# A decoder layer's feed-forward: gate and up projections as seven block products, and the down projection in a phase of its own

## The chip, the cores and the metric

The kernel runs on one core of a Trainium2 chip. The metric is the device time of one execution in microseconds. Three runs of the kernel before gave 1814.44, 1815.06 and 1816.88 us; the median is 1815.06 us.

## The reference, cut to what matters

One layer of a hybrid decoder, everything in fp32, over 1024 prompt tokens and 64 sample tokens (8 sequences of 8): RMSNorm, one input projection, a convolution module and a latent attention side by side, one output projection, a residual, then the feed-forward and a gated per-layer embedding:

```python
h = rms_norm(x, lp["norm_ffn"])
x = x + (jax.nn.silu(h @ lp["w_gate"]) * (h @ lp["w_up"])) @ lp["w_down"]
x = x + jax.nn.sigmoid(rms_norm(x, lp["norm_ple"]) @ lp["w_ple_gate"]) * (pe @ lp["w_ple_proj"])
```

The model width is 1024, the feed-forward width 2816 (22 tiles of 128), and there are 1088 tokens.

## The kernel before, in words

Five engines run instruction lists written out by hand, one list each, tied together by counting semaphores; nothing plans or reorders. SyncE (SP) issues nearly all DMAs. Every engine takes its list in order, so an instruction that waits holds all behind it.

**Precision.** Each fp32 operand of a large product is split in two: a high part (ScalarE, ACT, copies it to the float32r type) and a low part (full minus high, on VectorE, DVE, or on GpSimd, POOL). `split_mm` (lines 2001 to 2005) issues three matmuls, high by high, high by low and low by high, into one accumulator. The first two have the same stationary tile.

**Around the change.** The output projection goes token tile by token tile in the order 7, 6, 0, 1, 2, 3, 4, 5, 8 (`OUT_TILES`; its place in this list is a tile's slot; tile 8 holds the 64 sample tokens). After each tile come the residual (L1783), the norm (`nt_act`, `nt_dve_mean`, `nt_pool`, `nt_dve_scale`), a transpose on TensorE (`h_T`, L539), the gain (`gain_h`, L1797), a high part (ACT, L1240) and a low part (POOL, L891). All this for one tile lies beside the projection of the next.

**The feed-forward** is one loop of 11 groups (`GROUPS`). A group takes two feed-forward tiles s. For each, PE makes gate and up (u = 0, 1) in three token blocks of 384, 384 and 320 columns, each over 8 k-tiles: 2 x 3 x 8 `split_mm`, 144 matmuls. ACT takes silu of gate (L1336), DVE multiplies by up (L1907) and splits the product (L1910, L1911). Then come the group's 17 pieces of the down projection (`DOWN_ORDER`): 16 of six 512-column matmuls each, and one for the sample tokens without the split (`halves_mm`, L2015). DVE adds each piece to `x2` (L1919); the pieces use two PSUM banks in turn. The weights of each tile are split too: ACT L1320, L1331; DVE L1892, L1901. Activations stay in SBUF. In the last group DVE also prepares the first tile of the per-layer embedding (`part_h4`, L1939 to L1942), after pieces 12 and 14, and after the last piece it makes the low parts of the second half of `w_ple_gate` (L1930).

Of the kernel before, what the change touches and what calls it, by code (L numbers as in the profile page):

```python
# [18 lines left out]
P = 128  # L19
DM = 1024  # L20
SEQ = 1024
# [34 lines left out]
BLOCKS = [(0, 384), (384, 384), (768, 320)]  # L56
assert sum(n for _, n in BLOCKS) == NTOK
# [16 lines left out]
GATE_AFTER = [1 + max(OUT_TILES.index(t) for t in range(-(-NTOK // P)) if t * P < at + n) for at, n in BLOCKS]  # L74
# [38 lines left out]
def build(nc, A, O):  # L113
    ctx = ExitStack()
    with ctx:
# [8 lines left out]
        ident = sb("ident", [P, P])  # L124
        causal = sb("causal", [P, P])
        self_mask = sb("self_mask", [NS, NS])
        mhalf = sb("mhalf", [P, 4 * NH])
        inv_n = sb("inv_n", [P, 3 + 3 * NH])
        gcol = sb("gcol", [P, NCOL])
# [6 lines left out]
        unit_out = sb("unit_out", [1, 3])  # L136
# [5 lines left out]
        table = sb("table", [1, NSEQ * NPAGE], I32)  # L142
        with nc.sbuf_tensor("wo_hi7", [P, DM], F32R) as wo_hi7:
            pass
        w_uk = sb("w_uk", [P, LC, NH * DN])
        w_uv = sb("w_uv", [P, LC, NH * DV])
        stats = sb("stats", [P, 184])
# [3 lines left out]
        qT_s = sb("qT_s", [DQ, NH, NS])  # L151
        kT_s = sb("kT_s", [DQ, NH, NS])
# [189 lines left out]
        R = Region(w_out_end)  # L342
        w_raw = [R.take_window("w_raw0", 2, KC, P), R.take_window("w_raw1", 2, KC, P)]
# [44 lines left out]
        gate_s = R.take_window("gate_s", NTOK)
        wd_raw = [w[:, :, :].rearrange("p a n -> p (a n)") for w in (w_uk, w_uv)]
        a_s = [glu_s[:, s, :, :].rearrange("p a b -> p (a b)")[:, 0:NS] for s in range(2)]  # L390

        R = Region(shared_end)
        pg_at = [w_out_end, R.at]
        w_pg = [Region(at).take_window(f"w_pg{i}", KC // 2, DM) for i, at in enumerate(pg_at)]
        w_pg_lo_r = [Region(at).take_split(f"w_pg_lo{i}", KC // 2, DM)[1] for i, at in enumerate(pg_at)]
        R.take(KC // 2, DM)
        sg = R.take(DM)
        y_out = [R.take(DM), R.take(DM)]
        assert R.at <= b_keep_end
# [3 lines left out]
        R = Region(b_keep_end)  # L403
        pp_at = R.at
        w_pp = R.take_window("w_pp", PLE // P, DM)
        _, w_pp_lo_r = Region(pp_at).take_split("w_pp_lo", PLE // P, DM)
        w_pp_hi, w_pp_hi_r = R.take_split("w_pp_hi", PLE // P, DM)
# [3 lines left out]
        h4_at = R.at  # L411
        h4_full = R.take_window("h4_full", KC, P)
        _, h4_lo_r = Region(h4_at).take_split("h4_lo", KC, P)
        h4_hi, h4_hi_r = R.take_split("h4_hi", KC, P)
        xn4 = R.take(DM)
        assert R.at <= h_end
# [137 lines left out]
        def M_BANK(i):  # L554

            return 4 if i == 0 else 0
        X_BANK = [0, 4] + [0] * (NT - 2)
# [7 lines left out]
        def _(sp):  # L565
# [106 lines left out]
            def load_wd(g):  # L672
                for s in range(2):
                    sp.dma_start(wd_raw[s], wd_v[:, bass.ds(2 * g + s, 1), :].rearrange("p a n -> p (a n)")).then_inc(s_("wd_loaded"), 16)
# [10 lines left out]
            sp.wait_ge(s_("c_wout_done"), NT)  # L685
            load_gu(1, 1)
            load_wd(0)


            with sp.Fori(0, GROUPS - 1) as g:  # L690
                for s in range(2):

                    sp.wait_ge(s_("up_done"), 6 * g + 3 * s + 2)
                    load_gu(2 * g + s + 2, s)
                sp.wait_ge(s_("dn_done"), DOWNS * g + DOWN_S + 1)
                load_wd(g + 1)
# [6 lines left out]
            sp.wait_ge(s_("w_split"), 2 * GROUPS)  # L703
            sp.dma_start(w_pg[0], pg_v[0]).then_inc(s_("w_pg_loaded0"), 16)
            sp.wait_ge(s_("up_done"), 6 * GROUPS)
            for s in range(2):
                sp.dma_start(p_in[s], pp_v[PLE_TILES[s]]).then_inc(s_(f"p_loaded{s}"), 16)
            sp.dma_start(w_pg[1], pg_v[1]).then_inc(s_("w_pg_loaded1"), 16)
            sp.dma_start(w_pp, A["w_ple_proj"][0].rearrange("(k p) n -> p k n", p=P)).then_inc(s_("w_pg_loaded1"), 16)
            for j, t in enumerate(PLE_TILES):  # L710
                s = j % 2
                if j + 2 < NT:
# [1883 lines left out]
```

## Time and profile before

| | us |
|---|---|
| three runs | 1814.44, 1815.06, 1816.88 |
| profiled execution, first to last instruction (its span) | 1811.5 |
| PE busy | 1742.9 (96%) |
| DVE, ACT, POOL busy | 1033.6, 527.2, 389.2 |
| mean granted TensorE clock | 0.993 |
| feed-forward starts on PE | 889.36 |
| first down piece of the sample tokens, group 0 | 954.20 |
| the same piece, last group | 1668.19 |

The profiled execution has no time of its own beside its span; the span lies 3.6 us under the median of the runs, which holds what is around the first and the last instruction. In a timeline row the first number is the start in us from the span's start, the second the duration in us. Matmuls are pipelined, so the cost of one in a stream is the distance between starts, not its duration. In a row of groups the columns are count, busy us, mean ns of one, and the idle time before it with what ended it.

### The profile page before, as it was taken

Reading aid. Unit: us, or ns where it says so; the run is one execution under the profiler, and the core shown is the slowest. Engines: PE = TensorE matmul, PEld = TensorE weight load, DVE = VectorE, ACT = ScalarE, POOL = GpSimd, SP = SyncE. Lnnn points to the kernel's source line nnn. Section 1 sums busy time; section 2 is a strip of 40 time slices with the busy share of each in tenths; the row PEclk is TensorE's granted clock in tenths of the full one; section 3 lists DMA queues with packets and bytes.
Section 4 is the critical chain, followed back from the end, with each engine's and each line's share of the span. In section 5 each row is a group of like instructions: output and inputs, shape, how many; then the busy total and the mean of one; then the engine's idle time right before and its main releaser. Section 6 shows DMA issues by size and latency. Waiting matters only on the chain.

```text
span 1811.5 us, 27133 instructions
## 1 busy us (share of the span) xinstructions
PE 1742.9 (96%) x10236; PEld 1550.7 (86%) x10236; DVE 1033.6 (57%) x1680; ACT 527.2 (29%) x1042; POOL 389.2 (21%) x262
## 2 busy tenths in 40 slices
PE   7999899999999999899999999999999999999998
PEld 6999786766888888778899899898898998998886
DVE  5475886775888898856533424324334344244544
ACT  5202356554544444634311111111111111111111
POOL 2204594221556565513300000000000000000000
PEclk9999999999999999999999999999999999999999
DMA  6401000001422222120111111111111111112011
GB/s 199 121 5 42 14 1 0 1 26 32 143 62 55 68 68 70 54 82 1 47 47 47 47 46 46 46 46 43 27 46 46 46 46 46 46 70 79 30 42 44
DMA packets 109091, 91.89 MB, mean 51 GB/s; under 512 B 25587, under 2 KB 97808, under 8 KB 108989
## 3 DMA queue, kind: packets, MB, share of 16 engines
q1 hardware_dynamic: 106995, 89.63, 16.5%
q10 hardware_dynamic: 2002, 1.03, 0.2%
q8 instruction: 57, 0.93, 0.2%
q14 instruction: 37, 0.30, 0.1%
HBM read 84.73 MB, written 6.26 MB: 50 GB/s over the span
## 4 chain that ended last, share of the span: by engine, by line
PE 80%; DVE 7%; POOL 4%; ACT 3%; issue 3%; SPq 2%; DMA 1%; ACTq 0%; POOLq 0%; DVEq 0%
PE ps L2003 22%; PE ps L2005 22%; PE ps L2004 22%; POOL stats L762 2%; PE ps L2424 2%; PE ps L2250 1%; PE ps L539 1%; SPq L627 1%; PE ps L2015 1%; DVE arena L1810 1%; PE ps L2207 1%; DVE arena L1433 1%; PE ps L2312 1%; PE ps L2203 1%; PE ps L2209 1%
## 5 line engine op out<-in xcount | busy, mean ns | idle before, releaser
L2003 PE MATMUL ps<-h_hi,w_hi 128*128 128x384 f32 (+1 forms) x1056 | 345.6, 327 | 0.0
L2004 PE MATMUL ps<-h_lo,w_hi 128*128 128x384 f32 (+1 forms) x1056 | 345.4, 327 | 0.0
L2005 PE MATMUL ps<-h_hi,w_lo 128*128 128x384 f32 (+1 forms) x1056 | 345.4, 327 | 0.0
L1907 DVE TENSOR_TENSOR gate_s<-gate_s,ps 128x384 f32<-128x384 f32 (+1 forms) x66 | 35.1, 532 | 337.8 <-PE ps L2005 337.8
L896 POOL TENSOR_TENSOR arena<-arena,mhalf 128x32 f32<-128x32 f32 x32 | 176.4, 5513 | 129.2 <-DVE arena L1814 129.2
L533 POOL TENSOR_TENSOR stats<-stats,mhalf 128x1 f32<-128x1 f32 (+1 forms) x18 | 10.0, 554 | 887.5 <-DVE stats L523 887.5
L1919 DVE TENSOR_TENSOR arena<-arena,ps 128x512 f32<-128x512 f32 x187 | 128.4, 687 | 123.8 <-PE ps L2005 109.6
L2003 PEld LDWEIGHTS ps<-h_hi,w_hi 128*128 128x128 f32 x1056 | 198.5, 188 | 0.5
L2004 PEld LDWEIGHTS ps<-h_lo,w_hi 128*128 128x128 f32 x1056 | 198.5, 188 | 0.5
L2005 PEld LDWEIGHTS ps<-h_hi,w_lo 128*128 128x128 f32 x1056 | 198.5, 188 | 0.0
L2003 PE MATMUL ps<-cw_hi,pT_hi 128*128 128x288 f32 x512 | 161.8, 316 | 9.9 <-DVE pT_lo L1720 5.6
L1433 DVE SCALAR_TENSOR_TENSOR arena<-arena,tapw 128x1024 f32<-128x1024 f32 x120 | 161.7, 1348 | 1.5
L2004 PE MATMUL ps<-cw_lo,pT_hi 128*128 128x288 f32 x512 | 150.8, 294 | 0.0
L2005 PE MATMUL ps<-cw_hi,pT_lo 128*128 128x288 f32 x512 | 150.7, 294 | 0.0
L2003 PE MATMUL ps<-wd_hi,act 128*128 128x512 f32 x352 | 138.5, 393 | 0.3 <-DVE arena L1919 0.3
L1336 ACT ACTIVATE gate_s<-ps 128x384 f32<-128x384 f32 (+1 forms) x66 | 31.2, 474 | 365.2 <-PE ps L2005 365.2
L2004 PE MATMUL ps<-wd_lo,act 128*128 128x512 f32 x352 | 137.4, 390 | 0.0
L2005 PE MATMUL ps<-wd_hi,act 128*128 128x512 f32 x352 | 137.2, 390 | 0.0
L1187 ACT ACTIVATE arena<-ps 128x512 f32<-128x512 f32 x128 | 76.7, 599 | 123.8 <-PE ps L2005 123.7
L2003 PEld LDWEIGHTS ps<-cw_hi,pT_hi 128*128 128x128 f32 x512 | 96.1, 188 | 15.8 <-DVE pT_lo L1720 9.3
L1810 DVE TENSOR_REDUCE arena<-arena 128x8 f32<-128x512 f32 x128 | 86.4, 681 | 23.9 <-ACT arena L1188 23.2
L2004 PEld LDWEIGHTS ps<-cw_lo,pT_hi 128*128 128x128 f32 x512 | 96.3, 188 | 0.6
(341 smaller groups left out, 3555.0 us busy)
## 6 DMA issues: line engine op xcount, KB each, us to landing
arena<-in_cache_ckv SPq DMA_DIRECT2D x128, 128.0 KB, 2.0
w_raw<-in_w_gate SPq DMA_DIRECT2D x22, 512.0 KB, 4.0
w_raw<-in_w_up SPq DMA_DIRECT2D x22, 512.0 KB, 5.2
arena<-in_x_prompt SPq DMA_DIRECT2D x16, 512.0 KB, 5.5
w_uk<-in_w_down SPq DMA_DIRECT2D x11, 512.0 KB, 3.5
w_uv<-in_w_down SPq DMA_DIRECT2D x11, 512.0 KB, 4.2
gw_raw<-in_w_in SPq DMA_DIRECT2D x8, 512.0 KB, 6.1
w_out<-in_w_out SPq DMA_DIRECT2D x1, 4096.0 KB, 13.4
```

The lines of the kernel that those rows point to most:

```text
L762: return nc.gpsimd.tensor_tensor(out, ms, mhalf[0:ms.shape[0], 0:count], ALU.pow)
L896: nc.gpsimd.tensor_tensor(rstd_k[:, 4 * q:4 * q + 4, :], ms_k[:, 4 * q:4 * q + 4, :], mhalf[:, 0:4 * NH].rearrange("p (g h) -> p g h", h=N ...
L1187: nc.scalar.activation(ksq[n % 2].rearrange("p (a n) -> p a n", a=2), ps[:, bank:bank + 2, kc], ACT.Square)
L1336: nc.scalar.activation(gate_s[:, at:at + n], ps[:, 2 * b, 0:n], ACT.Silu).then_inc(s_("silu_ready"), 1)
L1433: ins = nc.vector.scalar_tensor_tensor(y_of(c), glu[:, c, k:k + SEQ], tapw[:, c, k:k + 1], y_of(c), ALU.mult, ALU.add)
L1810: nc.vector.reduce_sum(ms_k[:, g, :], ksq[g % 2].rearrange("p (h d) -> p h d", d=DN), AXX)\
L1907: ch.link(nc.vector.tensor_tensor(gate_s[:, c], gate_s[:, c], ps[:, 2 * b + 1, 0:n], ALU.mult))
L1919: nc.vector.tensor_tensor(d, d, ps[:, 6 + e % 2, :], ALU.add).then_inc(s_("dn_evac"), 1)
L2003: mm(out, left[0], right[0], start=start, stop=False)
L2004: mm(out, left[0], right[1], start=False, stop=False)
L2005: return mm(out, left[1], right[0], start=False, stop=stop)
L2424: last = mm(ps[h, O_BANK, 0:KL + 1], p_tok[:, g, :], pages[s][:, g, :], start=(g < 2), stop=(g >= NPAGE - 1))
```

## The change

The gate and up weights of a feed-forward tile form one matrix A of 2 x 2 blocks (rows gate and up, columns the lower and upper four k-tiles), and the normed tokens one matrix B (k-halves by token halves of 544). The eight block products of A by B become seven, with sums before and after them (U2, U3 and V5 are partial results, C11 and C12 gate, C21 and C22 up):

```
S1=A21+A22  S2=S1-A11  S3=A11-A21  S4=A12-S2     T1=B12-B11  T2=B22-T1  T3=B22-B12  T4=B21-T2
P1=A11 B11  P2=A12 B21  P3=S4 B22  P4=A22 T4  P5=S1 T1  P6=S2 T2  P7=S3 T3
C11=P1+P2   U2=P1+P6   V5=U2+P5   C22=V5+P7   U3=U2+P7   C12=V5+P3   C21=U3+P4
```

A product is 4 k-tiles by 3 splits by 2 column blocks of 272 columns, 24 matmuls. In the loop, both column blocks (two neighbouring PSUM banks) are issued behind each other on each stationary tile; in the first two tiles (written out ahead of the loop) one column block is finished before the other, since the operands become ready in parts. POOL makes the four weight sums, DVE all low parts of weights, the seven results and the two multiplications; the T sums and low parts of B are made once, by DVE and POOL, while PE works on the first two tiles. The activation of each tile goes to DRAM (`act_mid`). When all 22 tiles are done, a second phase of 11 groups reads two tiles of it and of `w_down` back, splits them, and makes the same 17 pieces with eight PSUM banks in turn (two in the last group). The low parts of `w_ple_gate` and `w_ple_proj` move from DVE to POOL. Buffers are laid out anew; three semaphores become one (`side_turned`). Cut to its core:

```diff
-BLOCKS = [(0, 384), (384, 384), (768, 320)]
+TH = NTOK // 2
+TC = TH // 2
+PRODUCTS = ["P1", "P2", "P6", "P5", "P7", "P3", "P4"]
+PRODUCT_BANK = {"P1": 0, "P2": 2, "P6": 4, "P5": 6, "P7": 0, "P3": 2, "P4": 4}
...
 SP
-            sp.wait_ge(s_("c_wout_done"), NT)
+            sp.wait_ge(s_("c_wout_half"), 1)
             load_gu(1, 1)
...
+            with sp.Fori(1, GROUPS - 1) as g:
+                for s in range(2):
+                    sp.wait_ge(s_("a_split"), 2 * NP * g + NP * s + NP)
                     load_gu(2 * g + s + 2, s)
+                    store_act(2 * g + (s - 1), 1 - s)
...
+            load_dn(1, 1)
+            store_act(PAIRS - 1, 1)
+            (w_pg[0], w_pp, p_in)
+            with sp.Fori(0, GROUPS // 2 - 1) as g:
+                for s in range(2):
+                    sp.wait_ge(s_("dn_done"), 2 * DOWNS * g + DOWNS * s + DOWN_S + 1)
+                    load_dn(2 * g + s + 2, s)
+            sp.wait_ge(s_("dn_done"), DOWNS * (GROUPS - 1))
+            (w_pg[1] in two parts)
...
 POOL, at the last tiles of the output projection and behind it
+                if j == NT - 1:
+                    pool.wait_ge(s_("m_xn"), NT)
+                    weight_sums(0, 32, 0, None)
+                    low_b("B21A")
                 nt_pool(pool, "c", j, P, 0)
-                if j >= 2:
-                    low_h(j - 2)
+            low_b("B21B"); sum_b("T3A")
             nt_pool(pool, "c", NT, NS, 0)
+            last_sum(0, 0, FIRST_A(0, "A12")); sum_b("T4A"); sum_b("T3B1"); sum_b("T4B1")
+            low_b("T1A"); low_b("T1B"); weight_sums(1, 32, 1, FIRST_A(0, "S3")); last_sum(...)
+            with pool.Fori(1, GROUPS) as g:
+                for s in range(2): weight_sums(...); last_sum(...)
+            low_pg_part(1, 0, 0); low_pg_part(2, 0, 2); low_pg(3, w_pp_lo_r, w_pp, w_pp_hi)
             for j, t in enumerate(PLE_TILES):
                 nt_pool(pool, "c", NT + j + 1, rows_of(t), 0)
+                if j == 0:
+                    low_pg_part(4, 1, 0)
+                    low_pg_part(5, 1, 2)
...
 DVE, behind the loop over the tiles of the output projection
+            sum_b("T1A"); first_low(0, "A11"); first_low(0, "A12"); first_low(0, "S2"); sum_b("T2A")
+            residual(NT - 1); gain_h(NT - 2); first_low(1, "A11"); (scale of slot 8)
+            sum_b("T1B1"); sum_b("T2B1"); first_low(1, "A12"); low_b("B22A"); gain_h(NT - 1)
+            sum_b("T1B2"); sum_b("T2B2"); sum_b("T3B2"); sum_b("T4B2"); first_low(0, "S4")
+            low_b("B22B"); low_b("T2A"); low_b("T2B"); first_low(0, "S1")
+            (C11 of both tiles, U2); first_low(0, "S3"); low_b("T3A"); low_b("T3B"); first_low(0, "A22")
+            (V5); low_b("T4A"); low_b("T4B")
...
+            def pair_dve(g, s, last):
+                low_a(..., "A22", s); low_next(1)
+                done("P2"); result(act_v[s][:, 0:TH], 2, U2[s]); low_next(2)
+                done("P6"); result(U2[s], 4, U2[s]);             low_next(3)
+                done("P5"); result(V5, 6, U2[s]);                low_next(4)
+                done("P7"); result(act_v[s][:, TH:NTOK], 0, V5); result(U2[s], 0, U2[s]); low_next(5)
+                done("P3"); result(V5, 2, V5);                   low_next(6); times_22(...)
+                done("P4"); result(U2[s], 4, U2[s]);             times_21(...)
+            def down_dve(g, s, end):
                 for e in range(DOWNS):
+                    if not end and e in (5, 8, 11, 14):
+                        low_dn(g + 1, 1 - s, (e - 5) // 3)
...
 PE
+            first(0, "P1", 0); first(0, "P2", 6); first(1, "P1", 2)
+            h_T(NT - 1)
+            first(1, "P2", 0); first(0, "P3", 2); first(0, "P6", 4); first(0, "P5", 6)
+            first(0, "P7", 0); first(0, "P4", 4); first(1, "P6", 6); first(1, "P5", 2)
+            first(1, "P7", 0); first(1, "P3", 6); first(1, "P4", 4)
+            def product(g, s, i):
+                pe.wait_ge(s_("a_split"), 2 * NP * g + (NP * s + i + 1))
+                for k in range(KH):
+                    for left, right in ((A_hi[a][1], B_hi[b][1]), (A_hi[a][1], B_lo[b]), (A_lo[a], B_hi[b][1])):
+                        for c in range(2):
+                            last = mm(ps[:, bank + c, 0:TC], left[:, k, :], right[:, k, c * TC:(c + 1) * TC], ...)
+                last.then_inc(s_("prod_done"), 1)
+            def down(g, s, start, end):
+                pe.wait_ge(s_("a_split"), 4 * g + (NP * PAIRS + 4))
+                for e in range(DOWNS):
+                    bank = 6 + e % 2 if end else dn_bank(e, s)
```

## Rows read from the trace of the kernel before

**Rows 1.** The page's busy us, share of the span and instruction counts.
```profile
PE 1742.9 (96%) x10236; PEld 1550.7 (86%) x10236; DVE 1033.6 (57%) x1680; ACT 527.2 (29%) x1042; POOL 389.2 (21%) x262
```

**Rows 2.** Gate/up stretch: us; busy of PE, PEld, DVE, ACT, POOL; clock; DMA.
```profile
960.50:1007.80 47.30, 47.30 (x287) 47.10 (x286) 15.36 (x22) 6.78 (x9) 0.00 (x0) 1.00 0.17 45
```

**Rows 3.** Chain of waits in order of time: groups 0 and 9.
```profile
954.20 1.87 PE ps L2015 x8
...
1595.80 1.87 PE ps L2015 x8
```

**Rows 4.** Timeline of PE, gate/up: 12 steps of 384 columns, then 320.
```profile
999.83 0.34 PE L2003 MATMUL ps<-h_hi,w_hi 128*128 128x384 f32 x1
1000.00 0.34 PE L2004 MATMUL ps<-h_lo,w_hi 128*128 128x384 f32 x1
...
1001.91 0.31 PE L2003 MATMUL ps<-h_hi,w_hi 128*128 128x320 f32 x1
```

**Rows 5.** The same, first and last of 22 steps of 320 columns.
```profile
930.65 0.31 PE L2003 MATMUL ps<-h_hi,w_hi 128*128 128x320 f32 x1
...
933.88 0.31 PE L2004 MATMUL ps<-h_lo,w_hi 128*128 128x320 f32 x1
```

**Rows 6.** Timeline of PE, 18 steps of 256 columns; then 13 steps of 288.
```profile
21.82 0.28 PE L2005 MATMUL ps<-hA_hi,gw_lo 128*128 128x256 f32 x1
...
23.92 0.28 PE L2005 MATMUL ps<-hA_hi,gw_lo 128*128 128x256 f32 x1
514.85 0.29 PE L2004 MATMUL ps<-cw_lo,pT_hi 128*128 128x288 f32 x1
...
516.56 0.29 PE L2005 MATMUL ps<-cw_hi,pT_lo 128*128 128x288 f32 x1
```

**Rows 7.** Groups by line: weight loads of the second matmul of `split_mm`.
```profile
L2004 PEld LDWEIGHTS ps<-h_lo,w_hi 128*128 128x128 f32 x1056 | 198.5, 188 | 0.5
```

**Rows 8.** Timeline of PE: the PSUM bank changes between these two.
```profile
882.24 0.39 PE L2010 MATMUL ps<-wo_lo,m_hi 128*128 128x512 f32 x1
882.47 0.40 PE L2009 MATMUL ps<-wo_hi,m_hi 128*128 128x512 f32 x1
```

**Rows 9.** Elementwise prices, groups by form: DVE, ACT, POOL.
```profile
L1942 DVE TENSOR_TENSOR h_lo<-h_full,h_hi 128x512 fp32r<-128x512 f32 x16 | 11.1, 692 | 0.6
L1320 ACT ACTIVATE w_hi<-w_raw 128x2048 fp32r<-128x2048 f32 x21 | 40.3, 1917 | 62.3 <-PE ps L2005 62.3
L891 POOL TENSOR_TENSOR h_lo<-h_full,h_hi 128x512 fp32r<-128x512 f32 x1 | 1.3, 1298 | 2.2 <-ACT h_hi L1240 2.2
```

**Rows 10.** DMA issues: KB each, median us to landing.
```profile
w_pg<-in_w_ple_gate SPq DMA_DIRECT2D x2, 2048.0 KB, 7.7
```

**Rows 11.** Timeline: DVE and POOL, three DVE instructions alone, two beside a POOL one.
```profile
75.34 3.92 DVE L1433 SCALAR_TENSOR_TENSOR arena<-arena,tapw 128x1024 f32<-128x1024 f32 x3
152.28 3.38 DVE L1433 SCALAR_TENSOR_TENSOR arena<-arena,tapw 128x1024 f32<-128x1024 f32 x2
152.46 2.13 POOL L805 TENSOR_TENSOR arena<-glu_s,tapw 128x496 f32<-128x496 f32 x1 [3.75 <-DVE arena L1445]
178.44 1.19 POOL L805 TENSOR_TENSOR arena<-glu_s,tapw 128x496 f32<-128x496 f32 x1 [2.14 <-DVE arena L1445]
```

**Rows 12.** Timeline around the start of the feed-forward.
```profile
884.10 0.74 DVE L528 TENSOR_SCALAR arena<-arena,stats 128x1024 f32<-128x1024 f32 x1
887.01 2.29 DVE L1884 TENSOR_TENSOR w_lo<-w_raw,w_hi 128x2048 fp32r<-128x2048 f32 x1 [2.17 <-ACT w_hi L1308]
889.22 2.47 DVE L1783 TENSOR_TENSOR arena<-ps,arena 64x1024 f32<-64x1024 f32 x2
888.00 3.56 POOL L891 TENSOR_TENSOR h_lo<-h_full,h_hi 128x1024 fp32r<-128x1024 f32 x1 [4.38 <-ACT h_hi L1240]
895.55 2.41 POOL L891 TENSOR_TENSOR h_lo<-h_full,h_hi 128x1024 fp32r<-128x1024 f32 x1 [1.87 <-ACT h_hi L1240]
889.36 0.45 PE L2003 MATMUL ps<-h_hi,w_hi 128*128 128x384 f32 x1
```

More of the change, by code:

```diff
@@ L400, in build @@
+        SLOT = [OUT_TILES.index(t) for t in range(NT)]
         R = Region(s_low_end)
@@ new lines, in product_half, with first @@
+            def product_half(name, bank, c):
+                a, b, w = LEFT[name], RIGHT[name], slice(c * TC, (c + 1) * TC)
+                for k in range(KH):
+                    last = split_mm(ps[:, bank + c, 0:TC], (A_hi[a][1][:, k, :], A_lo[a][:, k, :]), (B_hi[b][1][:, k, w], B_lo[b][:, k, w]),
+                                    start=k == 0, stop=k == KH - 1)
+                return last
+            def first(n, name, bank):
+                b = RIGHT[name]
+                pe.wait_ge(s_("a_split"), FIRST_A(n, LEFT[name]))
+                for c, part in enumerate("AB"):
+                    low = "low " + b + part
+                    if low in B_POOL:
+                        pe.wait_ge(s_("b_pool"), 1 + B_POOL.index(low))
+                    else:
+                        pe.wait_ge(s_("b_dve"), 1 + B_DVE.index(low))
+                    last = product_half(name, bank, c)
+                last.then_inc(s_("prod_done"), 1)
@@ new lines, in _ @@
+            first(0, "P1", 0)
+            pe.wait_ge(s_("x2_ready"), NT - 1)
+            first(0, "P2", 6)
+            pe.wait_ge(s_("x2_ready"), NT)
+            first(1, "P1", 2)
+            h_T(NT - 1)
+            pe.wait_ge(s_("p1_copied"), 1)
+            first(1, "P2", 0)
+            pe.wait_ge(s_("p1_copied"), 2)
+            first(0, "P3", 2)
+            pe.wait_ge(s_("c_hT"), NT)
+            first(0, "P6", 4)
+            pe.wait_ge(s_("c_done"), FIRST_C(0, "C11"))
+            first(0, "P5", 6)
@@ new lines, in _ @@
+            pe.wait_ge(s_("c_done"), FIRST_C(1, "C11"))
+            first(0, "P7", 0)
+            pe.wait_ge(s_("c_done"), FIRST_C(0, "U2"))
+            first(0, "P4", 4)
+            pe.wait_ge(s_("c_done"), FIRST_C(0, "V5"))
+            first(1, "P6", 6)
+            pe.wait_ge(s_("c_done"), FIRST_C(0, "C12"))
+            first(1, "P5", 2)
+            pe.wait_ge(s_("c_done"), FIRST_C(0, "U3"))
+            first(1, "P7", 0)
+            pe.wait_ge(s_("c_done"), FIRST_C(1, "U2"))
+            first(1, "P3", 6)
@@ new lines, in _ @@
+            pe.wait_ge(s_("c_done"), FIRST_C(0, "C21"))
+            first(1, "P4", 4)
+            def product(g, s, i):
+                name = PRODUCTS[i]
+                pe.wait_ge(s_("a_split"), 2 * NP * g + (NP * s + i + 1))
+                a, b, bank = LEFT[name], RIGHT[name], PRODUCT_BANK[name]
+                for k in range(KH):
+                    for left, right in ((A_hi[a][1], B_hi[b][1]), (A_hi[a][1], B_lo[b]), (A_lo[a], B_hi[b][1])):
+                        for c in range(2):
+                            last = mm(ps[:, bank + c, 0:TC], left[:, k, :], right[:, k, c * TC:(c + 1) * TC],
+                                      start=k == 0 and right is B_hi[b][1] and left is A_hi[a][1], stop=k == KH - 1 and left is A_lo[a])
+                last.then_inc(s_("prod_done"), 1)
@@ L2516, in p_T @@
                 last.then_inc(s_("ppT_done"), 1)
-            group(0, True, False)
-            with pe.Fori(1, GROUPS - 1) as g:
-                group(g, False, False)
-            group(GROUPS - 1, False, True)
+            down(0, 0, True, False)
+            down(1, 1, False, False)
+            with pe.Fori(1, GROUPS // 2) as g:
+                for s in range(2):
+                    down(2 * g + s, s, False, False)
+            down(GROUPS - 1, 0, False, True)
             for j, t in enumerate(PLE_TILES):
```

783 lines of the change are left out of this document (583 added, 200 removed).

## The prediction, made before the changed kernel ran

> **What bounds the kernel now.** The page comes first: PE is busy 96% of the span [rows 1]. The table of stretches shows 100% for PE in a gate/up stretch of a group, with DVE at a third [rows 2]. The chain of waits in order of time returns every group to the same PE instruction: nine periods between 954.20 and 1595.80, 71.29 us each [rows 3]. So in the feed-forward only PE's own work counts, and a matmul costs the distance between starts. Twelve steps of 384 columns take 1001.91 - 999.83 = 2.08 us, 0.1733 each [rows 4]; 22 steps of 320 take 3.23 us, 0.1468 each [rows 5]. Both are columns/2.4 GHz plus 13 ns.
>
> **The products.** Before, a feed-forward tile costs 48 x (2 x 0.1733 + 0.1468) = 23.69 us, 22 tiles 521.1 us. After, it costs 7 x 24 = 168 matmuls of 272 columns, a width that the trace does not have. The neighbours are 256 columns at 2.10/18 = 0.1167 us and 288 at 1.71/13 = 0.1315 us [rows 6]: 10 and 11.5 ns above columns/2.4. Between them 272 costs 0.1241 us, and 168 of them 20.85 us; 22 tiles 458.7 us. That removes **62.4 us**. The ends are 0.1167 (removes 89.8 us) and 0.1315 (removes 35.1 us); with the 13.3 ns of the wider ones it is 0.1267 (removes 52.9 us). I take the middle of the neighbours.
>
> I expect nothing from the same stationary tile standing under two column blocks. Before, the first two matmuls of a `split_mm` already share theirs, the second has a weight load of its own all the same [rows 7], and the step between the two is 0.17 us like the others [rows 4]. Nor does the change of bank after each matmul cost: a step across one takes 0.23 us at 512 columns [rows 8], where 512/2.4 GHz is 0.213. It could cost up to what lies above 0.213, 0.017 us, and this end I keep for a rival.
>
> **The other engines in the loop.** Per tile DVE makes 7 low parts of 512 columns, 7 results and 2 multiplications of 544. At 0.69 us per 512 [rows 9] that is 4.8 + 6.6 = 11.4 us of 20.85. ACT's 7 high parts and 3 pieces of 544 make 5216 columns at 1.92 us per 2048, 4.9 us; POOL's four sums 5.2 us [rows 9]. Every hand-over has room: P3 needs C11, which P2 lets go three products earlier (9 us); P4 needs U2 (9 us); the next tile's P1 needs U3, two products after P7 (6 us), its P2 needs C12 (3 us), its P6 needs C21 (6 us). Weights are loaded two tiles ahead and land in 8 us even at 2 MB [rows 10]. The down phase is the down part of each group in a row: 71.29 - 47.38 = 23.91 us, as before, with DVE at 17 x 0.69 + 4.9 = 16.6 us. The stores of activations lie beside PE. So these cost nothing.
>
> **POOL and DVE exclude each other.** This is what I expect to eat half of the gain. Three DVE instructions with both inputs in SBUF take 3.92 us alone, 1.31 each. With one POOL tensor_tensor between them, two take 3.38 us instead of 2.6, and the POOL one 2.13 us instead of the 1.19 it needs alone [rows 11]: 1.28 + 1.1 + 1.28 is 3.4 without any overlap. At 888.00 POOL waits for the end of DVE's 2048-column one at 889.30 and then takes its 2.41 us (3.56 in all), while DVE's next ones, which read PSUM, go on beside it, 2.47 us for two [rows 12]. The Trainium skill ("SBUF — State Buffer", section "SBUF: two separate sides") states this as an exclusive lock held for a whole instruction; by that rule, the trace agrees, and it is the rule that speaks against this change. It matters in three places.
>
> *Start.* From 884.1 [rows 12] to the second half of P4 of the first tile these come in dependent order. DVE with SBUF inputs: two sums and eight low parts of 1088 columns (10 x 1.2), sums of 832 and 256 (3.3), nine low parts of 512 (5.5), two scalings and a copy (1.8): 22.6 us. POOL, at 2.41 us per 1024 [rows 12]: five of 1088 (12.5), two of 832 (3.9), four weight sums (4.9), two small powers (1): 22.3 us. DVE from PSUM: residual 2.4, gains 1.9, four results 2.6, together 6.9 us. If all excludes, it ends at 884.1 + 51.8 = 935.9; if the PSUM part is fully hidden beside POOL, at 929.0. PE without a stall wants that operand at 889.4 + 17 x 12 x 0.1241 + 0.6 = 915.3 [rows 12]. So PE stalls 14 to 21 us over the first two tiles; I take **18**. Without exclusion, DVE alone (29.5 us) ends at 913.6, and the stall is near 0, the lower end. It begins early, at P1 and P2 of the second tile, since DVE's low parts stand behind POOL's sums.
>
> *First down groups.* The low parts for group 0 end about 1 us behind the last product (DVE has 4 low parts on top of its results): **1**. In group 0 POOL makes low parts of 2048 columns of the embedding weights, each about 4.7 us (twice the 2.41 of [rows 12]), while DVE's four low parts for group 1 must get between. Two of them wait for about a whole POOL instruction. DVE's slack is 23.9 - 16.6 = 7.3 us, and the waits come late in the group: **3**, ends 0 and 6.
>
> *Last group.* Two more such POOL instructions start when ACT has split the second half of `w_ple_gate`, which stands behind the transposes after piece 11, some 20 us into the group. That is where DVE makes the first half of the embedding's operand (after piece 12), a copy and a low part from SBUF, and here only two banks are in turn, so the next pieces wait for it. FIFO order gives two waits of 4.7 us: 9 us; one wait 4.7; I take **8**. Before, DVE did this work itself behind the last piece, hidden under the first half of the embedding's matmuls, so nothing comes back.
>
> **Sum.** -62.4 + 18 + 1 + 3 + 8 = -32.4 us. The span goes from 1811.5 to 1779.1; with the 3.6 us between span and median before, **1782.7 us**.
>
> **Rivals.**
> 1. *The exclusion costs little* (order of grants lets both get through, or the stalls overlap): the stalls are 5 us instead of 30, 1758 us. For it: POOL is idle between its instructions, and the estimate treats every instruction as in the way. Against it: [rows 11], both sides lose. Chance 0.2.
> 2. *A stationary tile used twice costs its overhead once*: of each two steps one is 0.1133 us, 1848 x 0.0108 = 20 us less than forecast, 1763 us. Against it: [rows 4, 7]. Chance 0.07.
> 3. *The loop itself is bound by DVE and POOL*: 11.4 + 5.2 = 16.6 us even if all excludes, below 20.85, so a missed hand-over is needed, such as C12 for the next P2 with its 3 us; one POOL sum (1.2 us) a tile in the way makes 22 x 1.2 = 26 us, 1809 us. Chance 0.08.
> 4. *Slower:* each matmul pays for the change of bank. With stalls of 30 us the kernel stands even at (62.4 - 30)/3696 = 8.8 ns more a matmul, a step of 0.1329 us. At the full 17 ns of [rows 8] it is 3696 x 0.017 = 63 us, 1846 us. For it: no stream before changes bank after every matmul. Against it: the streams of [rows 8] change after every second one and show no longer step there. Chance 0.04.
>
> A rule of the same skill ("TensorE: Matmul & The Clock Gate", section "Back-to-back issue gap") gives an isolated step of columns/2.4 plus 2.5 ns, by which the estimate for 272 columns would be 0.1158 us and the sum 31 us lower. The rows of 384 columns show 13 ns instead, so the rows decide.
>
> **How the numbers follow.** Forecast 0.61, rivals 0.2, 0.07, 0.08, 0.04. The forecast's own range is 1766 (stalls 13) to 1799 (step 0.1267 and stalls 37). The range takes in rival 1 and 2 and ends short of rival 3: 1753 to 1803. A difference of 0.2% (3.6 us) is about what a measurement of this kernel can tell from none. Faster: 0.94 (all but rival 4 and the tails of 3); within 0.2%: 0.02; slower: 0.04.
>
> **What would show it.** Right: starts of 272-column matmuls 0.124 us apart and a tile every 20.9 us in the steady loop; PE gaps before the second tile's P1 and P2 and the first tile's P3, P7, P4, summing to some 18 us, each released by DVE, whose own waits there coincide with POOL instructions; POOL sums of 1.2 us stretched to 2 or more; gaps of PE before down group 1 and in the last down group's pieces 14 to 16. Wrong: a step off 0.124 by over 2 ns (7 us per 2 ns), stalls at the start under 10 us, or PE gaps in the steady loop.

## The result, and the profile after

The changed kernel took 1799.61 us (median of 4 runs, 1797.08 to 1802.92), the kernel before on the same chip 1815.46: a ratio of 0.9916, 95% interval 0.9903 to 0.9928. It is 15.9 us faster; the forecast was 32.4 us faster, 1782.7 us. The time lies in the range that was given, and the direction and the mechanism hold; the gain is a little under half of what was worked out. A second set of the same kernel gave 1797.17 us and 0.9917 (0.9891 to 0.9944).

The page of the changed kernel (profiled execution, span 1799.7 us), beside [rows 1]:

```profile
PE 1703.7 (95%) x10764; PEld 1504.1 (84%) x10764; DVE 1226.0 (68%) x1825; ACT 615.6 (34%) x1179; POOL 543.2 (30%) x356
```

PE's busy time fell by 39 us, and the span by 12 us only. The table of stretches (us; busy of PE, PEld, DVE, ACT, POOL; clock; DMA) says where PE stood idle: the transition to the feed-forward, the steady loop, the first down groups, and the last one. The second row answers to [rows 2].

```profile
890.00:960.00 70.00, 56.65 (x377) 53.60 (x376) 67.37 (x64) 27.24 (x41) 37.47 (x19) 0.88 0.19 54
960.00:1380.00 420.00, 420.00 (x3353) 420.00 (x3353) 248.28 (x318) 125.71 (x197) 103.08 (x76) 1.00 0.26 79
1380.00:1430.00 50.00, 46.76 (x200) 35.30 (x199) 36.73 (x42) 13.18 (x8) 15.71 (x3) 0.97 0.39 144
1640.00:1680.00 40.00, 32.14 (x140) 24.70 (x139) 23.61 (x28) 8.61 (x9) 9.75 (x3) 0.87 0.01 4
```

The chain of waits in order of time has one piece in place of the nine periods of [rows 3] (start, length, what, matmuls):

```profile
960.49 418.09 PE ps L2996 x3336
```

418.09/3336 = 0.1253 us a step, 21.06 us a tile, and nothing is waited for in it. PE's waits outside it, from 840 to 1770 us (waiting group, what ended the wait: us in total, times, longest):

```profile
PE ps L2472 <- issue: 9.4, 2, 6.7
PE ps L2472 <- DVE arena L2392: 7.9, 1, 7.9
PE ps L2472 <- DVE F_B_r L650: 3.8, 4, 2.3
PE ps L2472 <- DVE wd_lo L2334: 3.2, 2, 2.5
PE ps L596 <- DVE arena L2081: 2.3, 2, 1.2
```

The longest wait at the start is put down to "issue". The timelines show what it was; DVE and POOL around it:

```profile
905.19 4.50 DVE L653 TENSOR_TENSOR A_lo<-w_raw,A_hi 128x512 fp32r<-128x512 f32 x1 [0.36 <-ACT A_hi L656]
905.44 1.27 POOL L1033 TENSOR_TENSOR w_raw<-w_raw,s2t 128x512 f32<-128x512 f32 x1
906.66 2.48 POOL L646 TENSOR_TENSOR F_B<-F_B,T_late 128x1088 f32<-128x1088 f32 x1
909.80 0.56 PE L2472 MATMUL ps<-B_hi,A_hi 128*128 128x272 f32 x1 [6.67 <-issue]
922.21 0.36 PE L2472 MATMUL ps<-B_late,S_hi 128*128 128x272 f32 x1 [2.73 <-issue]
```

A low part of 512 columns (0.69 us alone, [rows 9]) was held up by two POOL instructions one after the other, took 4.50 us, and 0.11 us behind its end P1 of the second tile began. The second wait under "issue", before P3 of the first tile, ends 0.10 us behind a low part of VectorE too (921.43 to 922.11). Is POOL's own lateness the cause, since VectorE and PE use its results? From 888 to 960 us VectorE's waits (7.8 us in all) are for PE and ACT, none for POOL, and PE's waits end with a low part of VectorE. VectorE is late by the length of its rows. The last down group shows the same thing at 9 and 7 times the price:

```profile
1648.26 9.20 POOL L1102 TENSOR_TENSOR w_pg_lo<-w_pg,w_pg_hi 128x2048 fp32r<-128x2048 f32 x2 [11.68 <-ACT w_pg_hi L1647]
1649.20 3.91 DVE L2410 CAST h_hi<-h_full 128x512 fp32r<-128x512 f32 x1
1653.15 4.87 DVE L2412 TENSOR_TENSOR h_full_r<-h_full,h_hi 128x512 fp32r<-128x512 f32 x1
1659.85 0.43 DVE L2410 CAST h_hi<-h_full 128x512 fp32r<-128x512 f32 x1
1660.31 0.69 DVE L2412 TENSOR_TENSOR h_full_r<-h_full,h_hi 128x512 fp32r<-128x512 f32 x1
```

The same two instructions take 0.43 and 0.69 us once POOL is done.

**The stages.** Five starts cut each trace: M1 the transposes near 786 us, M2 the last full tile's transposes before the feed-forward (888.50 before, 896.05 after), M3 the first down matmul, M4 the first matmul on `w_pg_hi`, and the end. An ordinary table, worked out from starts in the timelines:

```
kernel              0-M1   M1-M2  M2-M3  M3-M4  M4-end  M1-M4
before              785.7  102.8    -      -    135.4   890.4
before, again       786.5  102.8    -      -    135.4   890.4
changed             790.7  105.3  486.2  281.3  136.0   872.9
changed, again      788.9  105.4  486.4  278.7  136.0   870.4
narrow POOL sums    789.2  105.4  476.6  278.3  136.1   860.4
last parts on DVE   789.6  105.4  485.0  269.1  135.6   859.6
column blocks one
 after the other    786.2  105.4  486.8  278.7  136.0   870.9
more POOL in loop   788.8  105.4  494.1  279.3  136.5   878.8
sums on DVE         786.8  105.4  479.4  278.8  135.6   863.6
 + B11 low parts    789.7  102.9  479.1  280.6  135.6   862.6
 + embedding parts  790.5  102.9  479.1  268.7  135.6   850.7
 + other order      788.7  102.9  479.4  268.5  135.6   850.8
256 columns         787.0  105.4  463.1  281.6  136.0   850.1
288 columns         783.8  106.9  509.5  279.0  136.0   895.4
```

### The profile page after: what moved, and what is told of

The parts are those of the page before. It is cut to its first block, busy times and chain, and to the rows that moved or that the text cites. A ratio compares the mean times of both kernels' runs of the same rounds, so it can differ in the third digit from the quotient of the medians.

```text
span 1799.7 us, 28941 instructions
## 1 busy us (share of the span) xinstructions
PE 1703.7 (95%) x10764; PEld 1504.1 (84%) x10764; DVE 1226.0 (68%) x1825; ACT 615.6 (34%) x1179; POOL 543.2 (30%) x356
## 3 DMA queue, kind: packets, MB, share of 16 engines
q1 hardware_dynamic: 112995, 114.14, 20.3%
## 4 chain that ended last, share of the span: by engine, by line
PE 74%; DVE 11%; POOL 4%; ACT 3%; issue 3%; SPq 3%; DMA 1%; ACTq 0%; POOLq 0%; DVEq 0%
PE ps L2996 23%; PE ps L2472 13%; PE ps L2474 12%; PE ps L2473 12%; POOL stats L897 2%; PE ps L2893 2%; PE ps L2719 1%; SPq L734 1%; DVE arena L2139 1%; PE ps L2676 1%; PE ps L596 1%; PE ps L2484 1%; DVE arena L1744 1%; PE ps L2781 1%; PE ps L2672 1%
## 5 line engine op out<-in xcount | busy, mean ns | idle before, releaser
L2472 PE MATMUL ps<-wd_hi,a_hi 128*128 128x512 f32 x352 | 140.9, 400 | 11.1 <-DVE arena L2392 7.9
L2473 PE MATMUL ps<-wd_lo,a_hi 128*128 128x512 f32 x352 | 139.3, 396 | 0.0
L2139 DVE TENSOR_REDUCE arena<-arena 128x8 f32<-128x512 f32 x128 | 86.4, 680 | 23.9 <-ACT arena L1384 23.1
L2996 PE MATMUL ps<-T_hi,S_lo 128*128 128x272 f32 x480 | 99.5, 289 | 0.0
L2996 PE MATMUL ps<-T_hi,S_hi 128*128 128x272 f32 x480 | 99.4, 288 | 0.0
L2996 PE MATMUL ps<-F_B_r,S_hi 128*128 128x272 f32 x480 | 99.4, 288 | 0.0
L2472 PEld LDWEIGHTS ps<-wd_hi,a_hi 128*128 128x128 f32 x352 | 67.0, 190 | 36.4 <-DVE arena L2392 9.2
L2474 PEld LDWEIGHTS ps<-cw_hi,pT_lo 128*128 128x128 f32 x512 | 96.0, 188 | 0.0
L1033 POOL TENSOR_TENSOR s3t<-w_raw 128x512 f32<-128x512 f32 x22 | 29.7, 1351 | 165.2 <-DVE S_lo L653 164.4
L1930 DVE TENSOR_REDUCE stats<-ps 128x1 f32<-128x896 f32 (+4 forms) x64 | 48.4, 757 | 45.7 <-PE ps L2680 45.7
L2473 PEld LDWEIGHTS ps<-wd_lo,a_hi 128*128 128x128 f32 x352 | 67.1, 191 | 14.7
```

The lines of the kernel that those rows point to most:

```text
L1930: nc.vector.tensor_reduce(nmax_of(g, k), s_view(g, k)[:, 0:(unit_of(g, k)[2] + 1) * P], AXX, ALU.max, negate=True)\
L2139: nc.vector.reduce_sum(ms_k[:, g, :], ksq[g % 2].rearrange("p (h d) -> p h d", d=DN), AXX)\
L2472: mm(out, left[0], right[0], start=start, stop=False)
L2473: mm(out, left[0], right[1], start=False, stop=False)
L2474: return mm(out, left[1], right[0], start=False, stop=stop)
L2996: last = mm(ps[:, bank + c, 0:TC], left[:, k, :], right[:, k, c * TC:(c + 1) * TC], start=k == 0 and right is B_hi[b][1] and left is A_hi[ ...
```

## The experiments

Theory A: a GpSimd instruction and a VectorE instruction whose inputs are all in SBUF keep each other out for their whole length, and PE waits for what VectorE has late through it. Theory B: VectorE has too much work, or in the wrong order. The ratios are against the kernel before on the same chip; where a ratio stands there are four times of the kernel, elsewhere one. The chips differ: the kernel before has medians of 1813.97 to 1816.84 us on three of them.

**Both kernels again**, unedited, 1814.03 us (one run) and 1797.17 us.

> The kernel before, word for word, to see what one execution differs from the next in the stretch that both kernels share (up to 784 us). Theory D (the 5.0 us by which the changed kernel was late at 784 us, with a granted clock of 0.77 at 300 to 310 us, are the luck of one execution): this copy, or the copy of the changed kernel beside it, moves by several us at the same marker, and the dip in the clock is seen in either kernel or in neither. Theory E (the change does it, though no instruction of that stretch is changed): before stands at 785.7 again and after at 790.7 again.

> The changed kernel, word for word. Theory D: at the marker that stood at 790.7 us it stands 2 to 5 us earlier, the whole kernel is 1795 to 1800. Theory E: 790.7 again, with the same dip in the clock at 300 to 310 us.

Neither theory holds in full. Up to M1 the instructions of the two kernels are the same but for the numbers of semaphores and the places of buffers, and both traces of before stand at 785.7 and 786.5, the two of the changed kernel at 790.7 and 788.9. But of the other kernels below, all with that same stretch, the one with the blocks one after the other stands at 786.2, that with the sums on VectorE at 786.8, that with 288 columns at 783.8. So M1 moves by up to 7 us from trace to trace, and 5.0 us of this profiled execution's distance to the forecast is such a shift. One place of it is seen in the stretch 290 to 310 us of the two copies, before and then changed:

```profile
290.00:310.00 20.00, 19.17 (x99) 14.05 (x98) 9.41 (x15) 11.25 (x25) 3.63 (x2) 0.91 0.00 1
```
```profile
290.00:310.00 20.00, 19.38 (x87) 13.89 (x87) 8.13 (x12) 9.76 (x22) 2.36 (x1) 0.83 0.00 1
```

In the same 20 us PE gets through 12 fewer matmuls, at a granted clock of 0.83 against 0.91. From 280 to 290 us the clock is 0.83 to 0.88 in seven of the twelve traces of changed kernels, which stand at 788.8 to 790.7 at M1, and 1.00 in the other five (783.8 to 788.7) and in both of before. Whether the change makes the lower clock likelier there is open, and so is what else decides; the later stages are therefore compared from M1 on.

**POOL's sums narrow.**

```diff
-                b_sum(nc.gpsimd, name).then_inc(s_("b_pool"), 1)
+                b_sum(nc.gpsimd, name, 16).then_inc(s_("b_pool"), 1)   # 16 columns of each of the 4 rows
```

> GpSimd's four sums T3A, T4A, T3B1 and T4B1 at the start of the feed-forward are made 16 columns wide instead of 272 or 208 for each of 4 rows (what they leave out is not computed); about 10.6 us of GpSimd's time go, no instruction of VectorE. Theory A (VectorE's and GpSimd's elementwise instructions keep each other out, and the start waits for that): VectorE's stretched rows between 885 and 925 (2.9 to 4.5 us each) come back towards 1.3 us, the start stall of 13 us falls to 6 or less, 6 to 10 us off the changed kernel's 1799.6. Theory B (VectorE's own work at the start is too much, or its order is wrong): VectorE's own durations don't change, the stall stays within 2 us of 13, the kernel within 2 us of 1799.6.

1788.81 us, ratio 0.9865 (0.9848 to 0.9881), 8.4 us below the changed kernel on the same chip. M2 to M3 falls from 486.4 to 476.6 us, and no other stage moves. No VectorE instruction was touched, yet its rows came back: the low part that took 4.50 us takes 2.06, with POOL's sum between at 0.77:

```profile
901.57 2.06 DVE L653 TENSOR_TENSOR A_lo<-w_raw,A_hi 128x512 fp32r<-128x512 f32 x1 [0.37 <-ACT A_hi L656]
901.80 1.27 POOL L1033 TENSOR_TENSOR w_raw<-w_raw,s2t 128x512 f32<-128x512 f32 x1
903.03 0.77 POOL L646 TENSOR_TENSOR F_B<-F_B,T_late 128x64 f32<-128x64 f32 x1
```

Theory A is shown here, theory B (nothing changes) is out. PE stands idle for 7.5 us of 890 to 960, where it is 15.0 in the changed kernel's copy; 6 or less was expected. VectorE's own amount keeps the rest, as the following runs show.

**The last low parts back on VectorE.**

```diff
-                if j == 0:
-                    low_pg_part(4, 1, 0)
-                    low_pg_part(5, 1, 2)
...
+            for n, k in ((4, 0), (5, 2)):
+                dve.wait_ge(s_("w_high"), len(W_ORDER) + n)
+                nc.vector.tensor_tensor(w_pg_lo_r[1][:, k:k + 2, :], w_pg[1][:, k:k + 2, :], w_pg_hi[1][:, k:k + 2, :], ALU.subtract).then_inc(s_("w_low_dve"), 1)
```

> The low parts of the last two pieces of w_pg go from GpSimd, beside the last down group, back to VectorE after the last eviction, as in the kernel before. Theory A (exclusion): the cast that took 3.91 us and the low part that took 4.87 us take 0.4 to 0.7 again, TensorE's wait of 7.86 us before the per-layer embedding falls below 1.5, and the lower clock of 0.50 to 0.68 behind it goes as well: 8 to 10 us off 1799.6, or 1790 to 1792. Theory B (VectorE is late at the end by its own work): two more instructions on VectorE make the wait longer, 1800 or above. If only the wait and not the clock comes back: 1793.

1785.06 us, ratio 0.9836 (0.9819 to 0.9852): 12.1 us below the changed kernel, 2 more than expected. By the stages M3 to M4 falls by 9.5 us (0.55 of it a shorter wait before the second down group) and M2 to M3 by 1.4. VectorE has two more instructions there and is through sooner, since they take 4.49 us for both where POOL took 9.20, and stand behind what PE waits for:

```profile
1644.52 0.43 DVE L2407 CAST h_hi<-h_full 128x512 fp32r<-128x512 f32 x1
1644.99 0.69 DVE L2409 TENSOR_TENSOR h_full_r<-h_full,h_hi 128x512 fp32r<-128x512 f32 x1
...
1650.13 4.49 DVE L2435 TENSOR_TENSOR w_pg_lo<-w_pg,w_pg_hi 128x2048 fp32r<-128x2048 f32 x2
```

The clock is part of it. The stretches of 5 us after the wait in the changed kernel's copy, and then the one that answers here:

```profile
1650.00:1655.00 5.00, 0.17 (x1) 0.18 (x2) 5.00 (x3) 0.00 (x0) 3.62 (x1) 0.65 0.00 0
1655.00:1660.00 5.00, 5.00 (x15) 3.98 (x16) 3.26 (x6) 0.00 (x0) 0.00 (x0) 0.66 0.00 0
1660.00:1665.00 5.00, 5.00 (x23) 4.01 (x22) 1.96 (x5) 2.43 (x3) 0.55 (x1) 1.00 0.01 3
```
```profile
1650.00:1655.00 5.00, 5.00 (x23) 4.02 (x22) 4.93 (x4) 2.43 (x3) 0.00 (x0) 1.00 0.01 3
```

Behind the wait PE gets 15 matmuls through in 5 us instead of 23, at a granted clock of 0.66: for most of the stretch at 1.2 GHz, the lower of its two levels, and not at 2.4. That is (23 - 15) x 0.23 = 1.8 us on top of the 7.9 us of the wait. The last group, from the sample piece before it to M4, takes 42.5 us in the copy and 33.2 here: 9.3 us.

**The column blocks one after the other.**

```diff
-                for k in range(KH):
-                    for left, right in (...):
-                        for c in range(2):
+                for c in range(2):
+                    for k in range(KH):
+                        for left, right in (...):
```

> In the loop over the feed-forward's tiles each product finishes one column block (12 matmuls of 272 columns) before the other; in the changed kernel the two blocks alternate on each stationary tile. Nothing else differs. If alternating on one stationary tile brings nothing (the prediction's sum): a step stays at 0.1253 us, the kernel within 3 us of the changed one's 1797 to 1800. If it saves part of a weight load (the second rival): 3360 steps of the loop by more than 0.001 us each, 3.4 us and more slower than the changed kernel. If the alternation costs (two PSUM banks instead of one): faster by as much.

1795.48 us, ratio 0.9883 (0.9867 to 0.9900). The step from 980 to 1340 us is 360.14/2871 = 0.1254 us, against 360.14/2874 = 0.1253 in the changed kernel's copy, and M1 to M4 is 870.9 against 870.4. What it has less stands before M1. Two column blocks on one stationary tile bring nothing and cost nothing: the second rival and the fourth are both out.

**The sums on VectorE**, and **B11's low parts on VectorE**. The first moves T3, T4 and the low parts of T1 from POOL's list to VectorE's, the second also these:

```diff
-                if j == NT - 3:
-                    pool.wait_ge(s_("m_xn"), NT - 2)
-                    low_b("B11A")
-                if j == NT - 2:
-                    low_b("B11B")
...
+                if j in (NT - 3, NT - 2):
+                    low_b("B11A" if j == NT - 3 else "B11B")
```

> GpSimd's share of the start (the sums T3 and T4 of both column halves and the two low parts of T1, 15.8 us on GpSimd in 885 to 965) goes to VectorE, where the same shapes take 1.28 us each: about 7.5 us more on VectorE, 15.8 us less on GpSimd. Theory A (the two keep each other out, so what counts is their sum): the start stall of 13 us of idle TensorE falls by 4 to 8 us, the kernel is 5 to 10 us faster than the changed one. Theory B (VectorE's own amount of work sets the start): 7.5 us more work on the busy engine, 3 to 7 us slower than the changed one.

> As the kernel of the sums on VectorE, and the low parts of B11 in the last tiles of the out projection (2.53 us each on GpSimd, where a VectorE row of 0.48 us took 2.5) on VectorE too, behind the instruction that they held up. Theory A: TensorE's waits of 2.3 us in all before 886 go, 2 to 3 us less than the kernel of the sums alone. Theory B: they stay, since VectorE has 1.28 us more to do in each of the two places; 0 to 1 us more.

1787.76 us, 0.9850 (0.9828 to 0.9872), and 1790.04 us, 0.9854 (0.9837 to 0.9870). The first gives 7.0 us in M2 to M3 with more work on the engine that PE waits for: theory A again. The second gives the 2.5 us that it should in M1 to M2, and PE's wait on L2081 is gone; the timed runs do not show it (the intervals overlap, M1 stands 2.9 us later in its trace, and M3 to M4 is 1.8 us longer, nearly all of it at the wait before the second down group: 1.94 us instead of 1.63, and a granted clock of 0.77 instead of 1.00 in the 5 us behind it). The scaling that POOL held up, in the changed kernel and here:

```profile
863.90 2.54 POOL L650 TENSOR_TENSOR B_lo<-F_B,B_hi 128x1088 fp32r<-128x1088 f32 x1
864.19 2.54 DVE L2080 TENSOR_SCALAR arena<-arena,stats 128x512 f32<-128x512 f32 x1
```
```profile
863.24 0.48 DVE L2063 TENSOR_SCALAR arena<-arena,stats 128x512 f32<-128x512 f32 x1
864.70 1.28 DVE L650 TENSOR_TENSOR B_lo<-F_B,B_hi 128x1088 fp32r<-128x1088 f32 x1
```

**The embedding's low parts on VectorE too.** Three in the second down group, two behind the last eviction:

```diff
+                    if type(g) is int and g == 1 and e in (1, 3, 15):
+                        low_pg(1 + (1, 3, 15).index(e), 0, 2 * (e == 3))
```

> As the kernel before it in this list, and the low parts of w_pg and w_pp on VectorE: three in the second down group, where the pipe has eight banks of slack, two after the last eviction. Theory A: the wait before the second down group (2.5 us) and before the per-layer embedding (7.9 us, with the lower clock behind it) go, 12 to 14 us less than the kernel with B11 on VectorE alone; in all 1773 to 1780, less than both kernels. Theory B: 1795 or more.

1776.39 us, ratio 0.9779 (0.9763 to 0.9796): the fastest of those that compute everything, 40 us below the kernel before (0.0221 x 1815), and below the changed kernel by 21 us (medians of two chips), 25 (by the ratios), and 22.2 and 19.7 (M1 to M4 of its two traces). M3 to M4 falls by 11.9 us against the kernel with B11's parts alone, as expected. The engine that makes the low parts is twice as fast at it: 2.28 us for 2048 columns against POOL's 4.60.

**Another order at the start**, on top of that one: A11's and A12's low parts and the last residual go first.

```diff
-            sum_b("T1A")
             first_low(0, "A11")
             first_low(0, "A12")
-            first_low(0, "S2")
-            summed("T1A")
-            sum_b("T2A")
-
             residual(NT - 1)
+            sum_b("T1A")
```

> As the kernel with all low parts on VectorE (1776.4), but at the start the low parts of A11 and A12 and the last residual go ahead of the sum T1A, S2 and T2A behind them. Theory B' (what is left of the start stall is VectorE's amount of work, nearly without a gap from 888 to 940): P1 starts 1.3 us earlier, TensorE waits as much longer behind it, within 1 us of 1776.4. Rival (the order is what is left): the stall of 8.5 us shrinks by 2 or more, 1774 or less.

1777.59 us, 0.9787 (0.9771 to 0.9804), M1 to M4 850.8 against 850.7 us: nothing, as theory B' has it. What is left at the start is the amount of VectorE's work; its timeline has hardly a gap from 888 to 940 us.

**More POOL work in the loop.** S3 is made seven times a tile.

```diff
+                if type(n) is not int:
+                    for _ in range(6):
+                        ch.link(nc.gpsimd.tensor_tensor(s3t, A_raw[s]["A11"], A_raw[s]["A21"], ALU.subtract))
```

> In the loop GpSimd makes the sum S3 seven times instead of once per tile (the same value each time): its rows grow from 5.2 to about 12.7 us of a tile of 21.06 us. VectorE has 12.4 us a tile, 7.0 of them between tiles in SBUF alone (7 low parts, 2 multiplications) and 5.4 on PSUM. If GpSimd and VectorE run freely beside each other: no change, 21.06 us a tile. If only VectorE's SBUF instructions and GpSimd's keep each other out: 12.7 + 7.0 = 19.7 us of 21.06, which just fits; a tile of 21.1 to 22.5, the kernel up to 30 us slower, PSUM results at 0.71 us each as before. If all VectorE instructions are kept out: 12.7 + 12.4 = 25.1 us a tile, 80 us slower, and the results' rows stretch too.

1805.97 us (one run; the kernel before 1815.97 beside it). POOL is busy 287 of 420 us in the loop, where it was 103, and PE does not wait between 964 and 1380: 415.93/3300 = 0.1260 us a step. The stretch M2 to M3 is 7.7 us longer: one wait of 4.8 us at the loop's exit, and steps 0.7 ns longer. The groups from 1000 to 1360 us, of the changed kernel and then of this one, show who is kept out:

```profile
L2251 DVE TENSOR_TENSOR U<-ps,U 128x544 f32<-128x544 f32 x51 | 36.5, 717 | 26.3 <-PE ps L2996 26.3
L653 DVE TENSOR_TENSOR A_lo<-w_raw,A_hi 128x512 fp32r<-128x512 f32 x51 | 35.0, 686 | 23.4 <-ACT A_hi L656 23.4
```
```profile
L2258 DVE TENSOR_TENSOR U<-ps,U 128x544 f32<-128x544 f32 x51 | 36.6, 718 | 20.4 <-PE ps L3003 20.4
L653 DVE TENSOR_TENSOR A_lo<-w_raw,A_hi 128x512 fp32r<-128x512 f32 x51 | 76.6, 1528 | 0.0
```

The low part from SBUF goes from 686 to 1528 ns, the result that reads PSUM stays at 717. Of the three cases expected, it is the second, and the loop has room for 7.5 us more of POOL a tile. The Trainium skill ("SBUF — State Buffer", section "SBUF: two separate sides") names an exclusive lock between these two engines; the rows agree, and show that an instruction with one operand in PSUM is not held.

**Other widths in the loop.** 256 columns of each 272 (the rest left out), and 288 with the second block 16 columns early:

```diff
-                            last = mm(ps[:, bank + c, 0:TC], left[:, k, :], right[:, k, c * TC:(c + 1) * TC],
+                            last = mm(ps[:, bank + c, 0:256], left[:, k, :], right[:, k, c * TC:c * TC + 256],
```

> The changed kernel with 256 of each 272 columns in the loop's matmuls (the other 16 are left out, so its results are incomplete). The forecast's 0.1241 us for 272 columns was drawn between 0.1167 at 256 and 0.1315 at 288; 0.1253 was measured. If the point lies off that line because of its size alone: 0.1167 here, as before's gate. If these products cost more than the older matmuls of any size (their operands or their place): about 0.1179. 3360 steps of the loop, so the kernel is 25 to 29 us faster than the changed one, if VectorE (12.4 us of 19.7 a tile) still keeps up.

> The same with 288 columns in each of the loop's matmuls (the second block starts 16 columns early, so its results are wrong columns). By size alone: 0.1315 us a step; by the place of the products: about 0.1327. 20 to 25 us slower than the changed kernel.

1774.94 and 1816.98 us, one run each, with the kernel before at 1824.44 beside them. Each chain from 960 to 1340 us is one piece, 256 columns and then 288:

```profile
959.98 380.08 PE ps L2996 x3214
```
```profile
959.99 380.07 PE ps L2996 x2865
```

0.1183 and 0.1327 us a step, 1.6 and 1.2 ns above [rows 6]; M2 to M3 is 23.3 us shorter (25 to 29 was expected) and 23.1 longer than in the changed kernel's copy. So 272 columns, at 0.1253, lie on the line between their neighbours as the forecast drew it. (Matmul records can be missing, so the counts are good to some tenths of a per cent; the start of the loop at 960.3 and its end at 1381.4 give 421.1/3360 = 0.1253 without counting records.)

Do the products' matmuls cost more than older ones of the same size, as the second case of the expectation has it? Hardly: [rows 6] are short stretches at the fast end of their kind. The trace of before has longer ones, here first and last start of 46 steps of 256 columns and of 23 steps of 288:

```profile
75.10 0.28 PE L2004 MATMUL ps<-hA_lo,gw_hi 128*128 128x256 f32 x1
80.52 0.28 PE L2005 MATMUL ps<-hA_hi,gw_lo 128*128 128x256 f32 x1
158.50 0.30 PE L2003 MATMUL ps<-wl_hi,hA_hi 128*128 128x288 f32 x1
161.55 0.29 PE L2005 MATMUL ps<-wl_hi,hA_lo 128*128 128x288 f32 x1
```

These are 5.42/46 = 0.1178 and 3.05/23 = 0.1326 us, and over all unbroken streams of ten steps and more the means are 0.1174 (159 steps) and 0.1324 (1551 steps). Their middle is 0.1249. What is left to 0.1253 is 0.4 ns, and at 256 and 288 columns 0.9 and 0.3 ns; whether operands or their places cause that is open. It is not the alternation, by the run of the column blocks.

## Why the prediction was right in kind and wrong in size

Against its own span the forecast was 1779.1, and 1799.7 came: 20.6 us more. The step that failed is the price of a stall: the prediction counted a stall as idle time alone and put the lower clock behind it at nothing, without a reason. Its stalls, 18 + 1 + 3 + 8 = 30 us, came to 24.5 us of idle time (13.4, 0.7, 2.5 and 7.9) but cost 35.3. Beside it the step of the products was mis-sized (0.1241 us, 0.1253 measured), and two terms were missing. In the order of the sum:

- **What bounds the kernel; the other engines in the loop.** Right. 20 tiles run without a wait, and the third rival is out with room to spare.
- **The products, -62.4.** Mis-sized by 3696 x 0.0012 = **4.4 us**: the term is -58.0. The interpolation was sound, its anchors were not: they were 18 and 13 steps from the fast end, and the longer streams of the same trace give 0.1249. The second and the fourth rival, a saving or a cost in each step by the alternation, are out.
- **The start, +18.** P1 began at 896.9, and the first two tiles took until 960.3: 63.4 us for 336 x 0.1253 + 0.7 = 42.8 of work, so 20.6, **2.6 us** more. That the two numbers lie close is in part luck: 13.4 of the 20.6 are idle, 4.6 less than forecast, and of the other 7.2 some 5 are the clock, 0.88 over the stretch (about 50 matmuls at 0.227 us instead of 0.125). PE waited before P1 of the second tile (6.7 us) and P3, P7 and P4 of the first (3.4, 0.4 and 2.7), as forecast and each until a low part of VectorE was done, but not before P2 of the second tile. By the runs 9.8 us go when POOL's sums are narrow, and 7.0 when they move to VectorE.
- **Before the start, 0.** A step that was missing. The low parts of B11 on POOL beside the last tiles of the out projection were not weighed at all; they hold VectorE's scalings, and PE waits 1.1 us twice for them: **2.5 us**.
- **First down groups, +1 and +3.** The waits are 0.7 and 2.5 us. The first ends with a low part of the down weights at its own price (1.22 us). In front of the second, two of them took 3.90 and 3.81 us. Behind it the clock fell in this trace, and in the copy it did not; the second wait's end, and then 1410 to 1415 us of this trace and of the copy:

```profile
1409.33 0.50 PE L2472 MATMUL ps<-wd_hi,a_hi 128*128 128x512 f32 x1 [2.52 <-DVE wd_lo L2334]
1410.00:1415.00 5.00, 5.00 (x17) 3.93 (x16) 1.85 (x3) 2.82 (x2) 3.77 (x1) 0.66 0.00 0
1410.00:1415.00 5.00, 5.00 (x24) 4.14 (x23) 2.71 (x4) 1.06 (x1) 1.68 (x1) 1.00 0.00 0
```

  From M3 to the second group's sample piece it is 45.3 us here, 43.2 in the copy, and 41.0 in the kernel with all low parts on VectorE, which has the first wait too. So the two cost 5.0 us in this trace (0.7 + 4.3), **1.0 us** more than forecast, and 2.9 in the copy.
- **The down phase, 0.** The groups come every 24.135 us instead of 23.91, by 8 periods from 1427.57 to 1620.65: 11 x 0.22 = **2.4 us** that nothing in the prediction had. The periods alternate between 23.94 to 23.96 us, nearly the forecast, and 24.28 to 24.36 (last section).
- **Last group, +8.** The wait is 7.9 us. From the sample piece before it to M4 it is 43.0 us here, 42.5 in the copy and 33.2 in the two kernels without the wait (the last parts on VectorE, and all low parts there): with the lower clock behind it, it cost 9.7 us in this trace, **1.7 us** more than forecast, and 9.3 in the copy.
- The rest is the first 790 us (**5.0**, the shift of M1) and 0.7 behind M4.

4.4 + 2.6 + 2.5 + 1.0 + 2.4 + 1.7 + 5.0 + 0.7 = 20.3 of the 20.6 us. In the timed medians, 16.5 us short, the shift weighs less than in this trace. Rival 1, that the exclusion costs little (stalls of 5 us), is refuted: the stalls cost 35.3 us, and moving POOL's share to VectorE takes 20 to 22 us off M1 to M4, although VectorE then has more work. One sum of the prediction is off without weight for the forecast: 1.28 + 1.1 + 1.28 is 3.7, not 3.4, so the 3.38 us of [rows 11] leave room for 0.3 us of overlap.

## What to carry to other kernels

Work given to GpSimd "because it is idle" is charged to VectorE whenever both sides work from SBUF: it holds VectorE for its whole length, at twice the time that VectorE would need, so move it only into stretches where VectorE is idle, or reads PSUM. Follow such a clash to every place where a long instruction stands beside a short one on the path, not only to the largest. And where a stream of thousands of matmuls carries the sum, one nanosecond of its step is a term of its own: read it from the longest streams that the trace has, not from a short one, keep a margin, and add the clock to the price of each stall of several us.

## What was not expected of the hardware

- Behind most of PE's waits the granted clock was lower: 0.50 from 910 to 915 (after 6.7 us), 0.57 from 925 to 930 (after 2.7 us and another 0.7), 0.66 from 1655 to 1660 in the copy (after 7.9 us); 0.93 to 1.00 in the next stretch. The length of the wait alone does not decide it: the clock stayed at 1.00 after 2.3 us at 941, and before the second down group it fell after 2.5 us in this trace and 1.9 in the kernel with B11's parts on VectorE, but not after 2.0 in the copy.
- The step of 512-column matmuls in the down phase alternates from group to group: 0.2279 us where the activation's low part stands in `a_lo`, 0.2314 where it stands in `T_late_r` (94 steps each, 1453.98 to 1475.40 and 1429.71 to 1451.46). It is the 0.3 to 0.4 us between the two periods. The high parts and the weights lie in other places as well in every second group, so which operand does it is not shown. In the groups by form from 1430 to 1620 us the mean duration differs too:

```profile
L2474 PE MATMUL ps<-wd_hi,T_late_r 128*128 128x512 f32 x128 | 50.6, 396 | 0.0
L2474 PE MATMUL ps<-wd_hi,a_lo 128*128 128x512 f32 x127 | 49.4, 389 | 0.0
```

- Nor was a stretch of 780 us without one changed instruction the same from trace to trace: 783.8 to 790.7 us.
